# The first layer's second filter built within the projection, and squares of the first norm on ScalarE

### What is the reference?

```python
def rmsnorm(x, w):
    xf = x.astype(F32)
    y = xf * lax.rsqrt(jnp.mean(xf * xf, axis=-1, keepdims=True) + EPS)
    return (y * w.astype(F32)).astype(x.dtype)

def hyena_filter_spectra(length, w1, b1, freq, w2, b2, w3):
    ...
    h = h * jnp.exp(-t[:, :, None, None] * deltas)
    taps = jnp.concatenate([h[:, :, 0], jnp.zeros((1, HY_ORDER, HY_W), F32), h[:0:-1, :, 1]], axis=0)
    taps = taps / jnp.sum(jnp.abs(taps), axis=0, keepdims=True)
    return jnp.fft.rfft(taps, n=2 * length, axis=0)

def reference(...):
    for li in range(DEPTH):
        mod = (jax.nn.silu(c) @ w_ada[li] + b_ada[li])[:, None, :]
        ...
        h = rmsnorm(x, norm1[li]) * (1.0 + sc1) + sh1
        p = h @ w_in[li]
        ya, ya_c = diff_attention_branch(...)
        yb = hyena_branch(p, ...)          # uses hyena_filter_spectra of the layer
        yf = fourier_branch(p)
        yd, yd_c = deltanet_branch(...)
        x = x + g1 * merge_branches(h, (ya, yb, yf, yd), w_gate[li], w_branch[li], w_o[li])
        x = x + g2 * sq_relu_mlp(...)
```

### What does the change do?

The taps, scale and spectrum of the first layer's filter 1 move from the start into the projection, ahead of the second layer's two filters there; all three now go through the list `LATER`. Filter 0 of the first layer is built later within the start, and its spectrum takes the place that filter 1's had (its matmuls behind the norm's sum, its Nyquist row after chunk 4). The sums of filter 1 move from VectorE to GpSimd. ScalarE squares all eight slices of the residual right after copying them, into the buffers of the norm's output, and GpSimd only adds.

```diff
@@ -299,6 +299,7 @@
         HYW = 3 * 16
         HALF = L // 2 + 1
         FILTER_SMALL, FILTER_LARGE = 11 * 16, 3 * 16
+        LATER = [(0, 1), (1, 0), (1, 1)]
         TWO_PI = (6.28125, 0.0019340515136718750, 2 * math.pi - 6.28125 - 0.0019340515136718750)
         ROUND = 12582912.0
 
@@ -821,17 +822,13 @@
                         for k in range(KD):
                             b = fill(("x", k))
                             turn(b, [stage[:, m, k * P:(k + 1) * P] for m in range(NT)]).then_inc(filled, 1)
+                    if g == 2:
                         filter_taps(0, 0)
-                    if g == 2:
-                        filter_taps(0, 1)
+                    if g == 4:
                         columns(1)
-                    if g == 4:
+                    if g == 6:
                         filter_scale(0, 0)
-                    if g == 6:
-                        filter_spectrum(0, 0)
-                        filter_nyquist(0, 0)
                 mod_turn(0, FIRST_MODS - 1)
-                filter_scale(0, 1)
 
             def norm(li, which):
                 tk = toks(li) if which else slice(0, T)
@@ -930,14 +927,14 @@
                         if chunk == 7:
                             gates()
                         if chunk == 4:
-                            filter_nyquist(0, 1)
-                        if chunk in (4, 12):
-                            filter_taps(1, chunk // 12)
-                        if chunk in (8, 16):
-                            filter_scale(1, chunk // 16)
-                        if chunk in (10, 18):
-                            filter_spectrum(1, chunk // 18)
-                            filter_nyquist(1, chunk // 18)
+                            filter_nyquist(0, 0)
+                        if chunk in (8, 12, 16):
+                            filter_scale(*LATER[chunk // 4 - 2])
+                        if chunk in (4, 8, 12):
+                            filter_taps(*LATER[chunk // 4 - 1])
+                        if chunk in (10, 14, 18):
+                            filter_spectrum(*LATER[(chunk - 10) // 4])
+                            filter_nyquist(*LATER[(chunk - 10) // 4])
                         if chunk == 11:
                             gates_by_token()
                         if 16 <= chunk < 20:
@@ -1473,7 +1470,7 @@
             for li in range(DEPTH):
                 norm(li, 0)
                 if li == 0:
-                    filter_spectrum(0, 1)
+                    filter_spectrum(0, 0)
                 dn(li)
                 att(li)
                 hyena(li)
@@ -1818,13 +1815,19 @@
                         load_filter_tables()
                         filter_sine(1)
                         log_exp_tables()
-                    if g in (2, 3):
-                        filter_taps(0, g - 2)
+                    if g == 5:
+                        filter_taps(0, 0)
                     if g == 1:
                         for k in range(KD):
                             b = filled_bank(act, ("x", k))
                             step(copy(xT[:, k, :], b), S["x_ready"])
                             give_fill(act, ("x", k))
+                    if g in (1, 2):
+                        for k in range(4 * g - 4, 4 * g):
+                            if k < KD - 1:
+                                step(f(HN[0][:, k, :], xT[:, k, :], ACT.Square), S["x_ready"])
+                            else:
+                                f(tmp[:, 0, :], xT[:, k, :], ACT.Square).then_inc(S["last_sq"], 1)
                 for i in range(RING):
                     split_hi(act, split_strips[i])
 
@@ -1854,8 +1857,8 @@
                     act.wait_ge(S["x_added"], 24 * li + 8 * which - 1)
                     f(rstd[:, tk], xT[:, KD - 2, tk], ACT.Square).then_inc(S["last_sq"], 1)
                     act.wait_ge(S["x_added"], 24 * li + 8 * which)
-                act.wait_ge(S["sq_summed"], n + 1)
-                f(tmp[:, 0, tk], xT[:, KD - 1, tk], ACT.Square).then_inc(S["last_sq"], 1)
+                    act.wait_ge(S["sq_summed"], n + 1)
+                    f(tmp[:, 0, tk], xT[:, KD - 1, tk], ACT.Square).then_inc(S["last_sq"], 1)
                 if which:
                     hi_ahead(act, first_strip["wo", li] + 7)
                 elif li:
@@ -2032,14 +2035,15 @@
                     silu(0)
                     silu(1)
                     ahead(2)
-                    keep_spectra(0)
                     ahead(3)
                     gates()
-                    filter_taps(1, 0)
+                    filter_taps(0, 1)
                     silu(2)
                     silu(3)
                     ahead(4)
                     ahead(5)
+                    filter_taps(1, 0)
+                    keep_spectra(0)
                     silu(4)
                     silu(5)
                     ahead(6)
@@ -2634,23 +2638,16 @@
                 filter_angle(1)
                 for g in range(FIRST_MODS):
                     mod_cols(0, g)
-                    if g == 0:
+                    if g == 1:
                         filter_cut(0, 0)
                         filter_sums(0, 0)
-                    if g == 1:
-                        filter_cut(0, 1)
+                    if g == 3:
                         columns(1)
-                    if g == 2:
-                        filter_sums(0, 1)
-                    if g == 3:
+                    if g == 5:
                         filter_scale(0, 0)
-                    if g == 5:
-                        filter_spectrum(0, 0)
-                        filter_nyquist(0, 0)
                 amps(0, 0)
                 for i in range(RING):
                     split_lo(dve, split_strips[i])
-                filter_scale(0, 1)
 
             def mod_cols(li, g):
                 if in_work_bank(li, g):
@@ -2985,19 +2982,23 @@
                 if li == 0:
                     conv_block(0)
                     conv_block(1)
-                    filter_nyquist(0, 1)
-                    filter_cut(1, 0)
+                    filter_nyquist(0, 0)
+                    filter_cut(0, 1)
                     conv_block(2)
                     conv_block(3)
+                    filter_scale(0, 1)
+                    filter_cut(1, 0)
+                    conv_block(4)
+                    filter_spectrum(0, 1)
+                    filter_nyquist(0, 1)
+                    conv_block(5)
+                    gate_inputs()
                     filter_scale(1, 0)
-                    conv_block(4)
+                    filter_cut(1, 1)
+                    conv_block(6)
                     dve.wait_ge(spectra_kept, 16)
                     filter_spectrum(1, 0)
                     filter_nyquist(1, 0)
-                    conv_block(5)
-                    gate_inputs()
-                    filter_cut(1, 1)
-                    conv_block(6)
                     conv_block(7)
                     gate_values()
                     filter_scale(1, 1)
@@ -3395,11 +3396,11 @@
                         scaled(k, S["xa_ready"])
                     pool.wait_ge(S["xa_ready"], KD * n)
                 else:
-                    for k in range(KD - 1):
-                        pool.wait_ge(S["x_ready"], k + 1)
-                        squared(k)
+                    for k in range(1, KD - 1):
+                        pool.wait_ge(S["x_ready"], KD + k + 1)
+                        step(G.tensor_tensor(tmp[:, 1, :], hn[:, 0, :] if k == 1 else tmp[:, 1, :], hn[:, k, :], ALU.add),
+                             S["sq_summed"] if k == KD - 2 else pool_step)
                     pool.wait_ge(S["amp_ready"], 1)
-                    pool.wait_ge(S["x_ready"], KD)
                     for k in range(1, KD, 2):
                         scaled(k, pool_step)
                     pool.wait_ge(pool_step, counts[str(pool.engine), pool_step.name])
@@ -3459,8 +3460,8 @@
                 if li == 0:
                     for t in range(6):
                         low(t)
-                        if t in (2, 5):
-                            filter_sums(1, t // 5)
+                        if t in (2, 3, 5):
+                            filter_sums(*LATER[(2, 3, 5).index(t)])
                     for t in range(6, 12):
                         low(t)
                     pool.wait_ge(spectra_kept, 16 * DEPTH)
```

### What does the profiler show before the change?

How to read it: one execution, slowest core, us unless ns; L and a number is a source line. 1 busy time by engine, 2 the same in 40 slices (tenths; PEclk the granted TensorE clock), 3 DMA queues, 4 the chain that set the end, 5 groups by cost and what they waited for, 6 DMA issues and landing times.

```text
span 1957.4 us, 31847 instructions
## 1 busy us (share of the span) xinstructions
PE 1857.3 (95%) x11070; PEld 1522.9 (78%) x11070; DVE 1289.3 (66%) x2122; ACT 789.2 (40%) x1627; POOL 609.3 (31%) x553
## 2 busy tenths in 40 slices
PE   6999899999999999999999999898899899989999
PEld 2556788767588888777888887687787689989999
DVE  4755867666856765358765776759686655567574
ACT  2325534356243233333322322356435544445453
POOL 3433244622312111163200223434455521143030
PEclk8999899999999999999999999999999999999999
DMA  7433111332234443334556556223214335554564
GB/s 235 131 106 108 44 45 54 86 123 81 80 130 151 139 155 114 97 130 160 183 172 197 174 197 194 80 76 86 77 44 137 101 112 180 173 162 151 183 183 140
DMA packets 210925, 252.98 MB, mean 129 GB/s; under 512 B 11715, under 2 KB 176900, under 8 KB 209796
## 3 DMA queue, kind: packets, MB, share of 16 engines
q1 hardware_dynamic: 207088, 235.01, 38.3%
q10 hardware_dynamic: 3732, 16.60, 2.3%
HBM read 245.29 MB, written 6.29 MB: 129 GB/s over the span
## 4 chain that ended last, share of the span: by engine, by line
PE 68%; DVE 13%; issue 10%; POOL 4%; ACT 3%; DMA 1%; ACTq 1%; DVEq 0%; POOLq 0%
PE psum L651 54%; PE psum L646 13%; DVE big L2551 3%; DVE rstd L2551 2%; DVE big L2560 1%; POOL whl L1525 1%; POOL big L3518 1%; PE psum L757 1%; ACT big L1764 1%; DVE big L2853 1%; POOL big L3386 1%; ACT big L1767 1%; ACT whl L1516 1%; DVE hhl L2720 1%; POOL big L1615 1%
## 5 line engine op out<-in xcount | busy, mean ns | idle before, releaser
L651 PE MATMUL psum<-hhl,whl 128*128 128x512 f32 (+1 forms) x4416 | 833.3, 347 | 24.5 <-DVE hhl L2720 15.0
L651 PEld LDWEIGHTS psum<-hhl,whl 128*128 128x128 f32 x4416 | 698.6, 192 | 149.3 <-issue 40.5
L1516 ACT CAST whl<-raw 128x512 fp32r<-128x512 f32 x656 | 374.2, 618 | 806.2 <-PE psum L651 801.2
L1525 DVE TENSOR_TENSOR whl<-raw,whl 128x512 fp32r<-128x512 f32 x480 | 333.7, 737 | 320.8 <-ACT whl L1516 319.9
L651 PE MATMUL psum<-bigr,whl 128*128 128x512 f32 (+1 forms) x2688 | 475.2, 337 | 5.0 <-DVEq L3295 2.5
L651 PEld LDWEIGHTS psum<-bigr,whl 128*128 128x128 f32 x2688 | 412.6, 190 | 61.1 <-issue 6.9
L1525 POOL TENSOR_TENSOR whl<-raw,whl 128x512 fp32r<-128x512 f32 x176 | 232.9, 1345 | 377.8 <-ACT whl L1516 359.4
L646 PE MATMUL psum<-big 128*128 128x128 f32 (+8 forms) x1572 | 249.1, 332 | 23.4 <-DMA big<-in_hy_w_dram 5.4
L646 PEld LDWEIGHTS psum<-big 128*128 128x128 f32 (+4 forms) x1572 | 168.5, 180 | 81.2 <-issue 50.2
L651 PE MATMUL psum<-whl,hhl 128*128 128x512 f32 x672 | 162.9, 401 | 10.6 <-POOL whl L1525 8.7
L3518 POOL TENSOR_TENSOR big<-big,tmp 128x512 f32<-128x512 f32 (+1 forms) x64 | 64.6, 1023 | 346.0 <-DVE tmp L3292 345.3
(11 more groups left out here) (185 smaller groups left out, 1483.7 us busy)
## 6 DMA issues: line engine op xcount, KB each, us to landing
raw<-in_w_mlp_dram SPq DMA_DIRECT2D x128, 512.0 KB, 3.8
raw<-in_w_in_dram SPq DMA_DIRECT2D x88, 512.0 KB, 3.7
big<-in_w_ada_dram SPq DMA_DIRECT2D x88, 512.0 KB, 5.1
raw<-in_w_gate_dram SPq DMA_DIRECT2D x64, 512.0 KB, 3.5
raw<-in_w_branch_dram SPq DMA_DIRECT2D x32, 512.0 KB, 3.5
raw<-in_w_ada_dram SPq DMA_DIRECT2D x24, 512.0 KB, 5.6
raw<-in_w_o_dram SPq DMA_DIRECT2D x16, 512.0 KB, 3.4
hy_spectra<-big ACTq DMA_DIRECT2D x2, 2560.0 KB, 9.3
```

The source lines that it names most:

```text
L651: m = nc.tensor.matmul(o_, a(p_), b(q_), start=first and i == 0, stop=last and i == 2, skip_group_check=shared)
L1516: nc.scalar.copy(whl[:, r, 0, ks], raw_of(n)[:, ks]).then_inc(S["hi_ready"], 1)
L1525: ins = eng.tensor_tensor(whl[:, r, 1, ks], raw_of(n)[:, ks], whl[:, r, 0, ks].bitcast(F32), ALU.subtract)
```

### What were the times without the change?

| | |
|---|---|
| time before, median of 3 runs | 1950.65 us (1949.61 to 1951.37) |
| profiled execution | 1959.33 us, its span 1957.4 us |
| TensorE matmul busy over the span | 1857.3 us (95%) |
| VectorE, ScalarE, GpSimd busy | 66%, 40%, 31% |
| TensorE busy in 0 to 25, 25 to 50, 50 to 75 us | 9.12, 22.97, 24.46 us |
| granted clock there | 1.00, 0.66, 1.00 |
| DMA rate there | 300, 177, 193 GB/s |
| chain that ended last | TensorE 68%, VectorE 13%, issue 10% |

### What happened to the run time?

Slower: a run takes 0.55% more time than it did.

The changed kernel takes 1963.22 us (median of 4 runs, 1960.95 to 1964.17) against 1950.13 us before (4 runs, 1949.60 to 1951.37). The ratio is 1.0055, with a 95% interval of 1.0036 to 1.0074: slower by 7 to 14 us. It is the ratio of the means, with the profiled execution of 1959.33 us counted among those before; the medians lie 13.1 us apart. That is the direction that was forecast, at two to three times the size. The median of 1963.22 us lies just above the range that was given (1948.5 to 1961); the ratio, applied to the 1950.13 us before, puts the time at 1960.9, its upper end.

What follows compares the result with a forecast made beforehand. The prediction took TensorE's path to the scales, GpSimd's scaling behind them and the gapless projection as the bound. -10.9 + 16.1 = +5.2 us at most, about +4.5, gave 1955 us, with 8 chances in 10 of 1948.5 to 1961.

Steps and rivals of the forecast that it cites:

- The squares on ScalarE give nothing: Start: squares moved to ScalarE are off the path to the scales, as GpSimd idles before 67.63 us; no gain by themselves.
- The start loses 15.9 us of TensorE work: Path to the last modulation group: second filter's taps, 7.19 us, and first filter's spectrum and Nyquist row, 8.75, go.
- load waits and a lower clock take back some five: Start: load waits and more time at low clock leave the scales 10 to 11 us earlier, not the full 15.9.
- forecast 10 to 11 us: Start: the net gain, by which the scales of the first norm were to come earlier.
- the 1.5 us that was put down for them: Start: TensorE's expected loss to weight loads, with a two-group ring and 5.6 us for a strip to land.
- The lower clock: Start: more of it at low clock, where the remaining column sum costs about 3.5 us more than at the high one.
- 7.19 us for the taps: Start: time of the second filter's taps at the low clock, counted as removed from the path to the last group.
- In the projection the moved work costs its matmuls, 16.1 us: Projection, TensorE without gaps: taps 3.70, column sums 3.70, spectrum and Nyquist 8.74; 16.1 us more on the path.
- perhaps short waits: Projection: VectorE, ScalarE and GpSimd do their second-filter parts in gaps, perhaps with short waits; no size given.
- It would not be slower if the start gave back 17 us: Start: if loads keep up, clock stays high and ScalarE delays nothing, scales move about 17 us; time 1949.5 us.
- the forecast of +4.5 us: Whole kernel: start's -10.9 plus projection's +16.1, at most +5.2, taken as about +4.5 us; slower had chance 0.5.

### Why the forecast had the direction right and the size too small

The main cause of the slowdown is that the first layer's second filter moved from a start where removing it saves about 12 us into a projection where it costs about 21. The traces show it by landmarks: the first norm's scales come at 53.20 us instead of 64.94 (in a second profile of the kernel before, the one closer to its usual time), 11.7 us earlier, and the way from the scales to the first work behind the projection grows from 130.86 to 152.31 us, 21.4 longer. The sum is +9.7, where the ratio, 1.0055 (1.0036 to 1.0074), gives +7 to +14. (Against the first profile of the kernel before, whose start ran longer at half clock, it is -14.1 + 21.2 = +7.2.) Of the +9.7, 5.0 are two short waits for a bank and the half clock behind them, which go when the filter's taps are called one chunk of products later; 3.7 are the filter's column sum (eight products that add up its absolute values), which filled a wait of TensorE in the start and is paid in full in the projection; the last microsecond is spread over the start and the beginning of the projection.

With the filter left out of both places the kernel took 1940.96 us, 0.67% less than the kernel before and, by the ratios, 1.2% less than the changed one. That agrees in kind, a smaller gain and a larger price. The 13 and 24 us that it names for them are some 4 us too large for these two stages, since that execution was also shorter in the second layer, in a place that the move does not touch.

Step by step:

- *The squares on ScalarE give nothing, since they lie off the path to the scales.* Right. With this part of the change alone the kernel took 1951.88 us, a ratio of 0.9994 (0.9984 to 1.0003).
- *The start loses 15.9 us of TensorE work, and load waits and a lower clock take back some five.* The net came out nearly right, in part by luck: forecast 10 to 11 us, measured 11.7 against the second profile and 14.1 against the one that was read. The load waits came, and larger than the 1.5 us that was put down for them: from 36.7 us on TensorE waits for six weight strips, 0.3 to 1.6 us each, 4.8 us together. The lower clock did not come where it was priced: the changed kernel's column sum takes 3.62 us in the start, not twice that, and its granted clock is 1.00 from 25 to 50 us. In two other profiles of the same start it was 0.93 (with the taps called later) and 0.86 (with the filter left out, where the scales came at 55.23 us). And 7.19 us for the taps, read from a stretch at half clock, was no fixed price: in the second profile they take 3.70, and TensorE stands still for 3.38 behind them, because VectorE has not freed a bank. At full clock the removed work is 3.70 + 8.75 = 12.45 us, so little was taken back in the end. Not counting the filter's column sum was right, though the reason was not given: it ran about when the scales were ready (3.60 us from 64.12 on), while TensorE had to wait for the normalized residual in any case. Without it that wait is 5.94 us instead of 2.1 in all.
- *In the projection the moved work costs its matmuls, 16.1 us, and perhaps short waits.* This is the term that was mis-sized: 21.4. The matmuls were priced rightly: with the waits gone, the stretch behind the first sixty projection products is 16.1 us longer than before. What was missing is what their order does. The change calls the taps of the next filter directly after the column sum of the previous one. TensorE's results go to four work banks, taken in turn, so the taps that follow a column sum get three free banks, and for the fourth they need the column sum's own, which VectorE gives back only when its reciprocal has read it. So the taps stop after six of eight products. The reciprocal takes 3.36 us for 128x512, where a multiplication of the same size takes 0.69. (The Trainium skill, in "VectorE: DVE Perf Modes", section "First, the fixed hardware budget", says that the reciprocal is an iterative divide with a repeat count of 8. In this trace it takes 4.9 times as long as the multiplication.) The two waits are 0.73 and 0.81 us long, and behind each the granted clock is 0.50 for 3.4 us, in which TensorE makes 9 matmuls where it makes 17 in the 3.4 us behind. By these counts a tail costs about 1.6 us (an estimate: eight matmuls fewer at 0.2 us each), so a wait of 0.8 is worth 2.4. With the taps called one chunk later both waits and both tails are gone: the stretch behind the first sixty products falls by 5.0 us, the whole distance by 4.35, and the time to 1957.84, a ratio of 1.0019 (1.0007 to 1.0031). What then stays over the kernel before is 17.1 us in the projection against 11.6 in the start.
- *It would not be slower if the start gave back 17 us.* It gave 11.7. Even all 15.9 us of the removed work would not have paid for 21.4, though it would nearly have paid for the 16.1 of matmuls.

So the forecast of +4.5 us was -10.9 + 16.1 less a little, and the measured sum is -11.7 + 21.4. That the price of the moved work exceeds its own matmuls, and that it does so by the bank wait, is shown by moving the taps; that the squares are innocent is shown by running them alone. That the column sum was free in the start is read from the traces, and no run took it out alone. Not tried was a projection in which the waits of 0.2 to 0.7 us that remain for ScalarE are gone as well.

### What carries over to other kernels?

Work that is taken from a stage which also waits for loads comes back only in part, since the waits that it covered show up, and work that filled a wait does not come back at all; put into a stage where its engine has no gap it is paid in full. Before moving a chain of small steps, follow it on every engine that it visits: a step that wants several banks should not be called right behind one whose bank is held by a long instruction. A price read from a stretch at half clock should be checked against the same operation elsewhere in the trace before it goes into a sum.

### What did the runs show of the hardware?

A wait of TensorE of under a microsecond can cost three times its length: behind waits of 0.73 and 0.81 us the granted clock stood at half for 3.4 us, and without them the stretch was 5.0 us shorter. A wait of 0.66 us at 164.2 us in the same trace was followed by a granted clock of 1.00 and products at the usual pace (twelve in 3.01 us). What tells the two cases apart is not shown.

The time of one and the same kernel goes with the granted clock from execution to execution: of 19 on one chip, the fastest of the kernel before took 1948.84 us at a mean granted clock of 0.986, and the slowest 1958.82 us at 0.978. That spread is as large as the effect studied here, so medians of several executions were needed, and the start of one and the same instruction in two traces said more than their spans.
